# Four landing buffers instead of five for the rows of a modulation vector, and the gate broadcast behind them

**Trace summary.** How to read it: one execution, slowest core, us unless ns; L and a number is a source line. 1 busy time by engine, 2 the same in 40 slices (tenths; PEclk the granted TensorE clock), 3 DMA queues, 4 the chain that set the end, 5 groups by cost and what they waited for, 6 DMA issues and landing times.

```text
span 2547.5 us, 37980 instructions
## 1 busy us (share of the span) xinstructions
PE 2507.8 (98%) x13314; PEld 2080.4 (82%) x13314; DVE 1813.5 (71%) x2267; ACT 1294.0 (51%) x1853; POOL 157.0 (6%) x283
## 2 busy tenths in 40 slices
PE   7999999999999999999999999999999999999999
PEld 5877887888888888887878787887888888888887
DVE  4359898778988869887755555556688866676565
ACT  3369765544444445556433333335565655565544
POOL 0012000322200000000000000000000000000000
PEclk9999999999999999999999999999999999999999
DMA  9999787699987878786655555544588766656654
GB/s 399 416 332 382 268 305 256 233 332 340 328 283 247 280 257 298 283 314 206 210 161 172 171 171 168 166 168 158 158 286 284 263 198 189 188 168 205 194 192 165
DMA packets 220496, 623.94 MB, mean 245 GB/s; under 512 B 21060, under 2 KB 26468, under 8 KB 209120
## 3 DMA queue, kind: packets, MB, share of 16 engines
q1 hardware_dynamic: 205664, 554.76, 64.3%
q0 software_dynamic: 13904, 64.87, 7.0%
q10 hardware_dynamic: 816, 2.83, 0.3%
HBM read 616.57 MB, written 5.80 MB: 244 GB/s over the span
## 4 chain that ended last, share of the span: by engine, by line
PE 81%; DMA 8%; DVE 6%; issue 2%; ACT 2%; SPq 0%; DVEq 0%; ACTq 0%; POOL 0%
PE ps L2435 12%; PE ps L2375 11%; PE ps L2377 11%; PE ps L2376 11%; PE ps L2437 6%; PE ps L2821 6%; PE ps L2822 6%; PE ps L2823 6%; DMA raw<-in_w_down 2%; PE ps L2410 2%; DVE w_lo L1482 2%; PE ps L2414 2%; PE ps L2412 2%; DMA ada<-in_ada_w 2%; DMA slot<-in_ada_first 2%
## 5 line engine op out<-in xcount | busy, mean ns | idle before, releaser
L1482 DVE TENSOR_TENSOR w_lo<-raw,w_hi 128x1024 fp32r<-128x1024 f32 x762 | 927.1, 1223 | 508.2 <-ACT w_hi L831 506.2
L831 ACT ACTIVATE w_hi<-raw 128x1024 fp32r<-128x1024 f32 x762 | 804.2, 1058 | 885.9 <-PE ps L2377 370.9
L2435 PE MATMUL ps<-h_both,w_hi 128*128 128x512 f32 (+1 forms) x1392 | 485.3, 394 | 1.8 <-DVE h_both L1579 0.8
L2375 PE MATMUL ps<-w_hi,h_both 128*128 128x512 f32 x1152 | 461.3, 400 | 4.0 <-DVE h_both L1579 3.4
L2377 PE MATMUL ps<-w_hi,h_both 128*128 128x512 f32 x1152 | 449.2, 390 | 0.0
L2376 PE MATMUL ps<-w_lo,h_both 128*128 128x512 f32 x1152 | 448.5, 389 | 0.0
L2437 PE MATMUL ps<-h_both,w_lo 128*128 128x256 f32 (+1 forms) x1392 | 388.5, 279 | 0.0
L2435 PEld LDWEIGHTS ps<-h_both,w_hi 128*128 128x128 f32 x1392 | 261.0, 188 | 63.4 <-DVE h_both L1579 1.4
L1495 DVE SCALAR_TENSOR_TENSOR acc<-ada,cact,acc 128x1024 f32<-128x1024 f32 x224 | 288.4, 1288 | 7.1 <-DMA ada<-in_ada_w 3.3
L2821 PE MATMUL ps<-w_hi,f_hi 128*128 128x512 f32 x680 | 265.5, 390 | 1.5 <-DVE f_lo L1785 0.9
L2823 PE MATMUL ps<-w_hi,f_lo 128*128 128x512 f32 x680 | 264.6, 389 | 0.0
(11 more groups left out here) (282 smaller groups left out, 3023.6 us busy)
## 6 DMA issues: line engine op xcount, KB each, us to landing
ada<-in_w_ada SPq DMA_DIRECT2D x192, 512.0 KB, 4.3
raw<-in_ffn_w_up SPq DMA_DIRECT2D x160, 512.0 KB, 4.5
raw<-in_na_w_qkv SPq DMA_DIRECT2D x96, 512.0 KB, 4.8
raw<-in_w_gate SPq DMA_DIRECT2D x88, 512.0 KB, 5.1
raw<-in_w_up SPq DMA_DIRECT2D x88, 512.0 KB, 4.8
raw<-in_w_down SPq DMA_DIRECT2D x87, 512.0 KB, 5.6
raw<-in_ffn_w_down SPq DMA_DIRECT2D x86, 512.0 KB, 4.5
raw<-in_w_in_tiles SPq DMA_DIRECT2D x80, 512.0 KB, 8.1
```

The costliest lines, as they stand in the source:

```text
L831: act.activation(w_hi[:, s, :], raw[:, s, :], ACT.Copy).then_inc(hi_ready, 1)
L1482: dve.tensor_tensor(w_lo[:, s, :], raw[:, s, :], w_hi[:, s, :].bitcast(F32), ALU.subtract).then_inc(lo_ready, 1)
L2375: pe.matmul(o, hi_[:, k, a], wh, start=(k == 0), stop=False)
L2435: pe.matmul(ps[:, 4 * part + g, :].rearrange("p (a n) -> p a n", a=2)[:, :, n], w_hi[:, s, a], h_both[:, :, k, n], start=(k == 0 and ts[-1 ...
```

**Old kernel.**

| what | value |
|---|---|
| median of 3 runs | 2549.16 us (2548.13 to 2550.2) |
| the profiled execution | 2549.16 us, span 2547.5 us |
| busy over the span: PE, DVE, ACT, POOL | 98%, 71%, 51%, 6% |
| 300 to 320 us: PE, DVE busy; DMA share | 19.63, 19.79 of 20 us; 1.01 |
| 320 to 340 us: PE, DVE busy; DMA share | 19.02, 18.33 of 20 us; 0.87 |
| 380 to 400 us: PE, DVE busy; DMA share | 19.49, 19.44 of 20 us; 0.97 |
| 400 to 420 us: PE, DVE busy; DMA share | 20.00, 17.21 of 20 us; 0.80 |
| TensorE's waits from 285 to 425 us | for `rstd_ln` 1.0 us, three others 1.1 us in all |
| a row of `acc_s`, whole | 2.34 us of DVE |
| issue to landing of a 1 MB row, all 12 of `scale_w` | 4.9 / 8.0 / 14.3 us (min, median, max) |
| the same, issued from 380 to 425 us | median 8.2 us |

**Reference program.**

```python
mod = silu(c) @ ada_w + ada_b                       # (1, 6 * 2048)
sh1, sc1, g1, sh2, sc2, g2 = jnp.split(mod, 6, axis=-1)
h = rms_norm(x, mix_pre_g) * (1.0 + sc1) + sh1
y = hybrid_mixer(h, w_in, conv_w, conv_b, conv_ln_g, conv_ln_b, w_out)   # ends in mix @ w_out
x = x + g1 * rms_norm(y, mix_post_g)                # g1: "the gate", read from acc0
h = rms_norm(x, ffn_pre_g) * (1.0 + sc2) + sh2      # sc2: the vector summed in acc_s
```

**Patch.** The buffer `scale_w4` goes, and rows are spread over the four that are left. Row 2 is summed one tile earlier (tile 6 in place of 7), and its load is issued ahead of weight group 61 instead of behind group 63. `acc0`'s memory now takes rows 0, 2, 5, 8 and 11, so the gate's broadcast into `acc0` waits until row 11 has been used, and it stands in GpSimd's program behind all the row loads instead of behind row 5's. The load of row 5 now waits for row 2; that of row 14 for row 12 (before: 11), and that of row 15 for row 13 (before: 12).

```diff
         scale_w = [at("scale_w0", [P, 2, TILE], E + 12 * KB), ada, at("scale_w2", [P, 2, TILE], 112 * KB),
-                   at("scale_w3", [P, 2, TILE], 16 * KB), at("scale_w4", [P, 2, TILE], 120 * KB)]
+                   at("scale_w3", [P, 2, TILE], 16 * KB)]
...
-        scale_landed = [sem(f"scale_landed{i}") for i in range(5)]
+        scale_landed = [sem(f"scale_landed{i}") for i in range(4)]
...
-        SC2_K, SC2_LN, SC2_ATT, SC2_OUT = (0, 3, 7), (5, 7), (2, 1, 1, 1, 1, 1, 1, 2), (13, 15, 17, 19, 23, 25)
+        SC2_K, SC2_LN, SC2_ATT, SC2_OUT = (0, 3, 6), (5, 7), (2, 1, 1, 1, 1, 1, 1, 2), (13, 15, 17, 19, 23, 25)
         assert len(SC2_K) + len(SC2_LN) + sum(SC2_ATT) // 2 + len(SC2_OUT) == KD
-        SC2_HOMES = (2, 3, 2, 0, 1, 4, 0, 1, 4, 0, 1, 4, 0, 1, 4, 0)
+        SC2_HOMES = (2, 3, 2, 0, 1, 2, 0, 1, 2, 0, 1, 2, 0, 1, 0, 1)
+        SC2_ACC0_LAST = 11
...
-                if g == GROUPS - 1:
+                if g == G1_ALL[-1] + 5:
                     pool.wait_ge(ada_used, UNITS * 4 + 2 + 2)
                     scale_load(2)
...
             for k in range(3, KD):
-                if k < 6:
+                if SC2_HOMES[k] < 2 and k < 5:
                     pool.wait_ge(group_done, GROUPS - 5 + k)
                 else:
                     pool.wait_ge(ada_used, UNITS * 4 + 2 + 2 * (scale_before(k) + 1))
                 scale_load(k)
-                if k == 5:
-                    pool.wait_ge(ada_used, UNITS * 4 + 2 + 2 * 3)
-                    broadcast_gate()
+            pool.wait_ge(ada_used, UNITS * 4 + 2 + 2 * (SC2_ACC0_LAST + 1))
+            broadcast_gate()
```

**Forecast.** The prediction took TensorE to bound the stretch from 400 to 420 us. Row 2's move counted 0 and the late gate 4.7 us: 2549.16 + 4.7, about 2553.8 us, range 2550.5 to 2558 us.

**Effect.** The edit cost 0.51% of the run time.

| kernel | median of its runs | lowest to highest | runs |
|---|---|---|---|
| before | 2550.20 us | 2548.13 to 2552.33 | 5 |
| changed | 2562.87 us | 2561.98 to 2565.07 | 5 |

The changed kernel is slower: ratio 1.0051, 95% interval 1.0036 to 1.0065, or 12.7 us.

What follows compares the result with a forecast made beforehand.

Steps and rivals of the forecast that it cites:

- Mechanism and place: At tile 22 of w_out, a gate landed after 408.2 us stops TensorE, about 4.7 us at 413 us, not regained.
- Time of issue: On GpSimd's queue, row 15's load goes out near 402.6 us and the gate's broadcast near 403.1 us.
- Time to land: On GpSimd's queue, last loads took about 8 us; with one more megabyte behind, the gate lands near 413 us.
- Row 2: From 300 to 320 us, moving its sum and load only reorders VectorE's work: 0, at best 1 us gained.
- The microsecond at the norm: TensorE's idle microsecond at the norm that follows the row sums: gained at best, counted as 0.
- The sum: Whole kernel: 2549.16 us before plus 4.7 us of TensorE's stop, about 2553.8 us.
- The way to the other side: Weight loads pause while VectorE waits, the gate lands near 408 us, the norm's microsecond is gained: 2548.5 us.

**Why the prediction was wrong.**

The main cause of the loss is the late gate. The broadcast of g1 into `acc0` went to the end of a queue behind the loads of rows 14 and 15; it landed at 420.8 us, VectorE stood 10.4 us for it, and TensorE, the engine that bounds this kernel, stood 8.2 us at tile 22 of w_out. With only the broadcast moved ahead of those two loads, four buffers kept, the loss fell from 12.7 us to 2.2 us and the stop from 8.2 to 0.3 us. With row 2 and its load put back where they were, so that the four buffers and the late gate are all that is changed, the loss was 9.8 us.

- **Mechanism and place: right.** The forecast said that the gate would land after its need, that the need is 3.5 us of VectorE work ahead of tile 22, and that nothing behind it gives the stop back. The stops measured in three kernels with a late gate (2.2 us with five buffers and only the gate moved last, 6.5 us with row 2 put back, 8.2 us in the changed kernel) lie within 0.3 us of landing time less that need. The size of the stop was wrong, 4.7 us forecast and 8.2 measured, and the next two points are its parts: the gate was issued 1.5 us later than forecast and took 2.2 us longer to land.
- **Time of issue: right, but for a carry.** Forecast were 58.6 us behind row 6's load. The kernel with row 2 put back had 58.8. The changed kernel had 60.1, because high parts of two w_out tiles came late (VectorE idle 0.64 and 0.94 us before their low parts) and held rows 12 and 13. No trace shows whether its other executions had this too.
- **Time to land: the step that failed most on the path.** The forecast had the gate at 413 us, 9.9 us behind its issue: about 8 us for row 15's load, near 410.6 us, which leaves 2.4 us for the megabyte behind it. The 8 us were right (8.4 measured in the changed kernel, 8.2 with row 2 put back). The megabyte behind it took 4.2 and 4.0 us more, so that the gate took 12.1 and 11.7 us. The DMA view of the changed kernel from 408.7 to 420.8 us shows what shared the engines:

```profile
DMA packets 901, 4.36 MB, mean 360 GB/s; under 512 B 125, under 2 KB 125, under 8 KB 613
...
q0 software_dynamic: 385, 2.49, 52.3%
q1 hardware_dynamic: 516, 1.87, 40.1%
...
ada<-in_ada_w POOLq DMA_DIRECT2D x1, 1024.0 KB, 8.4
acc<-gates POOLq DMA_DIRECT2D x1, 1024.0 KB, 12.1
```

The software queue moved 2.49 MB, the rest of row 14, row 15 and the gate, while the weight queue took 1.87 MB in the same 12.1 us; at 360 GB/s a megabyte takes 2.9 us even with nothing beside it. The 12.2 us that the same broadcast took in the kernel before, with loads ahead of it too, stood in front of the forecast and was the better number. By the Trainium skill's "DMA: Bandwidth & Descriptors", section "Queues, rings and completion order", each DMA engine goes round between the queues it has work for, packet by packet. The trace fits as far as it goes: 52% and 40% of the engines' time, neither queue held off by the other; that they took turns one for one it does not show.
- **Half clock: left out of the sum.** After the 8.2 us stop TensorE's granted clock was 0.58 in the 5 us up to 425 us and 0.73 in the next 5; seven matmuls started 0.43 us apart in place of 0.23, 1.4 us more. It was the same with a stop of 6.5 us; with one of 2.2 us the windows there show a clock of 1.00 throughout. By the Trainium skill's "TensorE: Matmul & The Clock Gate", section "What's actually happening", the two levels are 1.2 and 2.4 GHz. The trace's spacing of nearly two to one fits.
- **Row 2: counted as nothing, and it was a small loss.** The forecast looked only at VectorE's order of work. But the load of row 2, a megabyte on the same queue, now ran ahead of weight groups that TensorE needs at a fixed place: their landing rose from a median of 7.8 us (8.9 and 9.1 in two other kernels without the early load) to 10.3, and TensorE waited 2.9 to 3.0 us for one in all three kernels with the early load, against 0.4 to 1.7 in the three without. The microsecond at the norm was won, as hoped for at best. By the times this part alone was worth 1.5 us, interval -1.3 to 3.3 us; that the wait is longer is shown by the traces, that the time is longer is not shown.
- **The sum.** Forecast were 4.7 us and 2553.8 us, measured 12.7 us and 2562.87 us; 1.0 us of the gap is the time before, 2550.20 us in place of 2549.16. With the stop at its measured size the forecast would have been 2557.3 us, just inside the range, whose upper end was 2558 us. The half clock (1.4 us) and row 2 (1.5 us), both put at nothing, and the time before took it past; 1.7 us of the measured time are then not accounted for.
- **Where the profiled execution lost it.** From row 6's load to the clearing of `acc0` it took 11.6 us more than the kernel before: 8.2 of stop, 1.4 of low clock and 2.0 more. Part of the 2.0 lies in the turn behind w_out, where one block ends and the next begins. Counted back from that clearing, both kernels have a drop of the clock at the same work (0.95 and 0.71 from 445 to 455 us before, 0.66 from 465 to 470 us changed); the changed one has another of the same size ahead of it (0.66 from 455 to 460 us), with TensorE busy, worth 1.7 us at most by an estimate (0.34 of 5 us). The 3.1 us ahead of row 6's load are 2.6 us more of wait for a weight group, 1.0 less at the norm and about 1.4 of a half clock behind that wait (0.83 from 310 to 320 us).
- **The way to the other side** asked for a queue that drains faster, since weight loads would pause while VectorE waits, and for a gate near 408 us. The weight queue did not pause in time: it took 40% of the engines' time while the gate was on its way, 42% in the kernel before. In no kernel with the gate last did the gate land before 412.5 us. Its 2548.5 us do not come out of its own terms either: 2549.16 less 1.0 is 2548.2.

Buffers fell from five to four in the same change. That costs nothing by itself that the times show: four buffers with the gate ahead took 2553.56 us, five buffers with the same early load 2552.85 us. With the gate last it does count, as the load of row 15 then waits for row 13 in place of row 12 and holds the gate back: the kernel before with only the gate moved last issued it 54.5 us behind row 6's load and lost 3.5 us, four buffers issued it at 58.8 us and lost 9.8 us. What stays open is why the clock dropped once more in the turn, and the 5.2 us that the profiled execution of the changed kernel lost after 486 us, which no other profiled execution shows and the median of 12.7 us does not hold.

**What to carry to other kernels.**

A one-off transfer needed at a fixed place should be issued at its need less the landing time that it has behind its neighbours on the queue, not that of a lone load; here a megabyte took 9.0 us behind the tail of one other load, and 12.1 us behind a whole one and the tail of another. Work out the latest landing that costs nothing (consumer's start less the work in between), since each microsecond past it was a microsecond of the bounding engine here, and after the stops of 6.5 and 8.2 us some 1.4 us more for the clock. When a load is moved forward for the sake of one engine, look at what stood behind it on the same queue: it moves back. And when a buffer is taken away, follow each load that now waits for a later use, and whatever stands behind that load in the program.

**What the runs showed of the hardware.**

A stop of TensorE of 2.9 us at the same place, for the same slot, was followed by a granted clock of 0.83 from 310 to 320 us in one kernel (the kernel before with row 2 and its load moved ahead) and 1.00 in another (the changed kernel with the gate's broadcast ahead of rows 14 and 15). The stretch up to row 6's load took 97.3 and 95.9 us in them, so the same stop cost about 1.4 us more or less by whether the clock fell, in one execution of each; why it fell in one and not in the other is not shown. Windows of the two, in that order:

```profile
310.00:320.00 10.00, 8.77 (x60) 6.64 (x64) 7.31 (x12) 2.99 (x6) 0.53 (x1) 0.83 1.01 414
```

```profile
310.00:320.00 10.00, 7.95 (x68) 6.22 (x72) 8.72 (x15) 3.92 (x7) 0.53 (x1) 1.00 1.02 417
```
